# Sums of squares for two l2 norms: from one-column matmuls on TensorE to transposes and reductions on VectorE with a small TensorE fold

### What is the reference?

```python
def _l2norm(t):
    return t * lax.rsqrt(jnp.sum(jnp.square(t), -1, keepdims=True) + RMS_EPS)
...
qkv = jax.nn.silu(_causal_conv(qkv, conv_w)).astype(f32)
q, k, v = jnp.split(qkv, [GDN_KW, 2 * GDN_KW], axis=-1)
q = _l2norm(_heads(q, GDN_HEADS)) * GDN_KEY_DIM ** -0.5
k = _l2norm(_heads(k, GDN_HEADS))
```

### What does the change do?

In slot 32, behind the last convolution tap, VectorE now transposes the squares of q, and then of k, in 32x32 blocks (128x1024 each), and sums every transposed block over its 32 columns (`tensor_reduce`, to 128x32). That leaves the sum over the four 32-partition quarters, which TensorE does with `fold`, a 128x32 selector that adds the quarters: 4 matmuls with 16 columns each, one for each 32 output partitions, to the same place in `pt`. They wait for the VectorE sums, and stand in slot 33 ahead of `grams(0)`, where the 16 matmuls stood in slot 32. `fold` is made once at the start.

```diff
+        sq_sum = sb("sq_sum", [P, 2, 32])
+        fold = sb("fold", [P, 32])
...
                 def ssq():
-                    pe.wait_ge(S["cv_sq"], at("cv_sq", 2))
+                    pe.wait_ge(S["fold"], 1)
+                    pe.wait_ge(S["sq_red"], at("sq_red", 2))
                     pe.wait_ge(S["o_ab"], at("o_ab", 2))
-                    for a in (0, 1):
-                        for t in range(NT):
-                            for h in range(HEADS):
-                                n, c = a * 8 + t * 4 + h, 4 * a + h
-                                ins = pe.matmul(pt[:, 3, n:n + 1], sqr[:, c * SEQ + t * P:c * SEQ + (t + 1) * P], ones[:, 0:1],
-                                                start=True, stop=True)
+                    r = sq_sum[:, :, :].rearrange("p a (h t m) -> p m a t h", h=HEADS, t=NT)
+                    for m in range(4):
+                        d = pt[32 * m:32 * m + 32, 3, 0:16].rearrange("p (a t h) -> p a t h", a=2, t=NT)
+                        ins = pe.matmul(d, fold[:, :], r[:, m, :, :, :], start=True, stop=True)
                     ins.then_inc(S["ssq_mm"], 1)
...
-                    if q == 32:
+                    if q == 33:
                         ssq()
-                    if q == 33:
                         grams(0)
...
+            dve.wait_ge(S["masks"], 1)
+            dve.tensor_reduce(fold[:, :], ident[:, :].rearrange("p (q i) -> p i q", q=4), AX.X, ALU.add).then_inc(S["fold"], 1)
...
+                def sq_part(a):
+                    dve.wait_ge(S["x_affine"], NT * (3 * l + 1))
+                    dve.wait_ge(S["cv_sq"], at("cv_sq", a + 1))
+                    dve.transpose(lnw[:, a, :], sqr[:, a * 1024:(a + 1) * 1024]).then_inc(S["sq_tr"], 1)
+                    dve.wait_ge(S["sq_tr"], at("sq_tr", a + 1))
+                    dve.tensor_reduce(sq_sum[:, a, :], lnw[:, a, :].rearrange("p (b j) -> p b j", j=32), AX.X,
+                                      ALU.add).then_inc(S["sq_red"], 1)
...
                         if q in (30, 31, 32):
                             conv(2, q - 29)
+                        if q == 32:
+                            sq_part(0)
+                            sq_part(1)
```

More of the change, by code:

```diff
@@ L41 @@
     "ln_bn": 12, "ln_mv": 6, "ln_x": 12, "convw": 1, "pad": 1, "sp_arg": 4, "sp_abs": 1, "sp": 1,
-    "lg": 4, "beta1": 1, "beta": 1, "lgu": 8, "ccol": 1, "dec_arg": 1, "fox_b": 2, "nrm_c": 5,
+    "lg": 4, "beta1": 1, "beta": 1, "lgu": 8, "sq_tr": 2, "sq_red": 2, "ccol": 1, "dec_arg": 1, "fox_b": 2, "nrm_c": 5,
     "fox_s": 2, "fox_max": 2, "fox_neg": 2, "fox_rec": 2, "fox_p": 2, "sb_z": 2, "sb_abs": 1, "sb_sp": 1,
@@ L52 @@
 }
-ONCE = ["rows_in", "x_in", "acc_zero", "first_row", "cols_T", "cols", "sc_ready", "pro", "ada", "gate_bc", "ada_in0", "ada_in1",
+ONCE = ["fold", "rows_in", "x_in", "acc_zero", "first_row", "cols_T", "cols", "sc_ready", "pro", "ada", "gate_bc", "ada_in0", "ada_in1",
         "acc_row", "clr", "raw_in0", "raw_in1", "raw_in2", "raw_in3", "raw_in4",
```

### What did one profiled run look like?

One profiled execution on the slowest core, in us unless ns is written; L12 is line 12 of the kernel. 1 busy time (PEld: TensorE's weight loads), 2 busy tenths in 40 slices (PEclk: granted clock), 3 DMA queues, 4 the chain that ended last, 5 costly groups with the idle time before them and its releaser, 6 DMA issues.

```text
span 1384.3 us, 18624 instructions
## 1 busy us (share of the span) xinstructions
PE 1320.7 (95%) x7396; PEld 1102.5 (80%) x7396; DVE 971.7 (70%) x1227; ACT 660.3 (48%) x974; POOL 127.1 (9%) x218
## 2 busy tenths in 40 slices
PE   2899999999999999999999999989999999999996
PEld 2688888798888777888878888879978878788885
DVE  6577765597776767888467877468787667676555
ACT  0544443667744436444344444256775353544431
POOL 6000001000000010001100000100000001100000
PEclk7899999999999999999999999999999999999999
DMA  9688873866555447888549888457656542785550
GB/s 354 213 277 280 278 268 86 272 214 201 169 193 183 139 132 244 281 278 279 200 139 303 275 277 292 144 162 255 216 184 194 184 150 86 245 285 187 191 192 31
DMA packets 194086, 295.24 MB, mean 213 GB/s; under 512 B 14248, under 2 KB 158160, under 8 KB 194000
## 3 DMA queue, kind: packets, MB, share of 16 engines
q1 hardware_dynamic: 173488, 220.57, 47.6%
q0 software_dynamic: 20512, 73.48, 17.6%
HBM read 292.97 MB, written 1.05 MB: 212 GB/s over the span
## 4 chain that ended last, share of the span: by engine, by line
PE 82%; DVE 7%; ACT 4%; issue 2%; DMA 2%; SPq 2%; POOL 1%; POOLq 0%; ACTq 0%; DVEq 0%
PE pg L927 71%; PE pt L952 1%; DVE wlo L1504 1%; PE pt L887 1%; ACT lnw L512 1%; DMA wraw<-in_w_in_dram 1%; SPq L257 1%; DMA wraw<-in_ffn_w_up_dram 1%; ACT whi L530 1%; PE pt L1255 1%; PE pt L1242 1%; PE pt L896 1%; DVE cv L1671 1%; PE pt L1257 1%; SPq L265 1%
## 5 line engine op out<-in xcount | busy, mean ns | idle before, releaser
L1504 DVE TENSOR_TENSOR wlo<-wraw,whi 128x1024 fp32r<-128x1024 f32 (+1 forms) x408 | 480.0, 1202 | 185.3 <-ACT whi L530 185.0
L530 ACT ACTIVATE whi<-wraw 128x1024 fp32r<-128x1024 f32 (+1 forms) x408 | 405.9, 1035 | 223.3 <-PE pg L927 130.9
L927 PE MATMUL pg<-whi,hhi 128*128 128x512 f32 x1024 | 416.2, 406 | 10.4 <-DVE hlo L1492 9.6
L927 PE MATMUL pg<-whi,hlo 128*128 128x512 f32 x1024 | 404.9, 395 | 0.0
L927 PE MATMUL pg<-wlo,hhi 128*128 128x512 f32 x1024 | 404.9, 395 | 0.0
L927 PEld LDWEIGHTS pg<-whi,hhi 128*128 128x128 f32 x1024 | 196.3, 192 | 53.7 <-DVE hlo L1492 11.8
L927 PEld LDWEIGHTS pg<-whi,hlo 128*128 128x128 f32 x1024 | 195.7, 191 | 42.6
L927 PEld LDWEIGHTS pg<-wlo,hhi 128*128 128x128 f32 x1024 | 196.2, 192 | 39.3 <-issue 1.0
L1528 DVE SCALAR_TENSOR_TENSOR acc<-aw,sc,acc 128x1024 f32<-128x1024 f32 x128 | 163.8, 1279 | 0.0
L927 PE MATMUL pg<-whi,athi 128*128 128x512 f32 x352 | 141.0, 401 | 0.0
L927 PE MATMUL pg<-whi,atlo 128*128 128x512 f32 x352 | 139.2, 396 | 0.0
(11 more groups left out here) (322 smaller groups left out, 1333.5 us busy)
## 6 DMA issues: line engine op xcount, KB each, us to landing
wraw<-in_ffn_w_up_dram SPq DMA_DIRECT2D x176, 512.0 KB, 5.7
aw<-in_w_ada_dram POOLq DMA_DIRECT2D x128, 512.0 KB, 4.6
wraw<-in_w_in_dram SPq DMA_DIRECT2D x104, 512.0 KB, 5.1
wraw<-in_ffn_w_down_dram SPq DMA_DIRECT2D x88, 512.0 KB, 4.6
pro<-in_w_ada_dram SPq DMA_DIRECT2D x8, 1024.0 KB, 14.0
wraw<-in_w_branch_dram SPq DMA_DIRECT2D x16, 512.0 KB, 4.3
wraw<-in_w_o_dram SPq DMA_DIRECT2D x16, 512.0 KB, 4.1
lnw<-in_ln_g_dram POOLq DMA_DIRECT2D x5, 512.0 KB, 4.1
```

The costliest lines, as they stand in the source:

```text
L530: act.activation(hi_view(n)[:, 0:size], wraw[:, q, o:o + size], ACT.Copy).then_inc(S["w_hi"], 1)
L927: ins = pe.matmul(out_ap, a[i], b[j], start=first and n == 0, stop=last and n == 2, skip_group_check=group)
L1504: dve.tensor_tensor(lo, a, hi_view(n)[:, 0:size].bitcast(F32), ALU.subtract).then_inc(S["w_lo"], 1)
```

### What were the times without the change?

| | |
|---|---|
| time, median of 3 runs | 1382.29 us (1381.63 to 1386.39) |
| the profiled execution, span | 1384.3 us |
| TensorE (PE) busy | 1320.7 us, 95% |
| VectorE (DVE) busy | 971.7 us, 70% |
| ScalarE (ACT) busy | 660.3 us, 48% |
| share of PE in the chain that ended last | 82% |
| mean granted TensorE clock | 0.971 |

### Did it help?

The edit cost 0.61% of the run time.

The changed kernel took 1392.44 us in the median (1390.66 to 1393.04, 4 runs) against 1383.24 us for the kernel before, ratio 1.0061 with a 95% interval of 1.0043 to 1.008. A second comparison, on another chip and beside the last experiment, gave 1390.58 against 1385.53 us, ratio 1.0039 (1.0021 to 1.0056). So the change costs about 0.4 to 0.6%. The kernels vary by several microseconds from run to run (31 runs of the kernel before on one chip lay between 1380.26 and 1391.29 us), so the place of the loss is read from the traces, and the medians say only whether the whole agrees.

A forecast was written before the change was run, and what follows sets the result against it. TensorE was taken to set the time where the change acts; Gram matrices starting 1.2 and 2.6 us later plus 2 x 2 us of lowered clock gave 7.8 us more, so 1390 us, range 1383 to 1397.

The forecast's parts named there:

- The wait: Ahead of the fold: VectorE's four operations take about 4.9 us behind the last tap; TensorE idles about 7 us.
- The unseen transpose of 128x1024: VectorE's transpose of the squares, in no trace, priced like a reduction of as many elements: 1.21 us, an estimate.
- The fold: TensorE, ahead of the Gram matrices: 4 matmuls, 8 passes at 5.01/32 = 0.16 us, 1.3 us.
- The clock: Half clock after the new idle time costs 2 us behind the Gram matrices' start, in each layer.
- The sum: Gram matrices start 1.2 us later in layer 0, 2.6 in layer 1; with 2 x 2 for the clock, 7.8 us.
- VectorE's load: VectorE's later work fits into its idle time behind the four operations, so nothing is gained back or lost further on.
- The rival: Not slower: transposes and reductions take half the price, both folds 2.4 us earlier, about 1385 us; same 0.40, faster 0.09.

The follow-up runs named there:

- the last experiment: Changed kernel with VectorE's transposes and sums made twice in each layer, the fold waiting for the second: 1397.7 us, ratio 1.0099 to the kernel before.

### Why was the prediction right?

The forecast was 1390 us, slower by 7.8 us; the kernel took 1392.44 us against 1383.24 in one comparison and 1390.58 against 1385.53 in another, and the traces show 6.5 us more where the change acts, from the first square to the end of the second Gram matrices in each layer. The main cause: TensorE stands still for 7.86 us in each layer until VectorE has transposed and summed the squares, and then runs at half clock, which is 4.1 of the 6.5 us, as filler matmuls in the wait showed. With the fold's wait alone taken away and VectorE's work kept, the kernel took 1385.43 us, ratio 1.0008 to the kernel before; with VectorE's sums made twice, the wait grew to 12.68 us and the ratio to 1.0099.

- **The wait.** It was forecast that VectorE could begin only behind the last convolution tap, that its four operations would take 4.9 us, and that TensorE, with one slot of matmuls to do meanwhile, would idle for about 7 us. The four operations ran from 354.74 to 359.64 us, 4.9 us, and the idle time was 7.86 us: counted from the squares, it ended when it was forecast to end and began 0.9 us sooner, since the one-column passes had waited 0.8 us for ScalarE and the matmuls that stand there now do not. The unseen transpose of 128x1024, priced like a reduction at 1.21 us, took 1.24 us.
- **The fold was the mis-sized term.** Its 8 passes were priced at 1.3 us, by the 5.01/32 = 0.16 us of a one-column pass of before. They took 0.31 us, 0.04 us each, so the fold alone put the forecast 2.0 us too high over two layers. The old price held half clock in part (in layer 1 a pass took 3.70/32 = 0.116 us), but the new pass was cheaper still. Old and new differ in their weight loads: 128x128 of squares for each old pass, 128x32 of selector for each new one; the trace gives the loads 192 ns and 139 ns, overlapping. The Trainium skill ("TensorE: Matmul & The Clock Gate", section "LDWEIGHTS (loading the stationary operand)") lets a load grow with its columns; estimated by its formula, 107 ns for 128 columns and 27 ns for 32. The trace agrees in the direction and not in the size, 192 against 139 ns. The passes also differ in moving columns (1 and 16) and in the output partitions (128 and 32), and no run changes one of these alone; which of them makes the new pass cheap is not shown.
- **The clock.** Forecast as 2 us in each layer, behind the start of the Gram matrices. These took 5.26 and 4.35 us, against 2.64 us in each layer before, so 2.6 and 1.7 us more. When 16 filler matmuls kept TensorE at work through the wait, the granted clock stayed at 1.00 and the two stretches lost 4.1 of their 6.5 us, with the wait for the sums as late as ever.
- **The sum.** The Gram matrices started 0.3 and 1.9 us later, counted from the squares, where 1.2 and 2.6 us were forecast, and took 2.6 and 1.7 us more: 6.5 us for a forecast of 7.8. The forecast has a slip of its own: in layer 1 the sums at 1029.2 us and a fold of 1.3 us put the Gram matrices at 1030.5 us, not at the 1030.3 it went on with, so its terms add up to 8.0 us. The fold's 2.0 us too much stand against some 0.5 us too little, in the clock and in the 0.1 us from the last sum to the fold. The mechanism was right; that the total came so close owes a little to errors of opposite sign.
- **VectorE's load.** The forecast that it fits into idle time held: the kernel before, with the same four operations added and nothing reading them, took 1383.95 us beside 1383.83 us, ratio 1.0003 (0.998 to 1.0025).
- **The rival.** A chain of half the price would have ended near the kernel before. The chain was not shorter, but the wait can be filled: with the first Gram matrices, which do not need the sums, put ahead of the fold the kernel took 1384.55 us, ratio 0.9986 (0.9967 to 1.0004).

What remains open: the medians of the variants with filler and with the other order fell some 2 to 3 us further than their stretches explain. Their intervals do not separate this from chance, and the traces show where such differences can come from: the part between the two stretches took 646.9 us in the changed kernel, where 32 one-column passes of another stage were followed by half clock, 638.1 us with filler and 637.6 us with VectorE's sums made twice, where they were not. Why the clock falls there in one execution and not in another is not shown.

### What carries over to other kernels?

Work taken off the busiest engine is worth nothing if that engine then waits for the engine that took it over: compare when the new producer can end, in its fixed order, with when the consumer has run out of other work. Here the four operations were free on VectorE (1.0003 with nothing waiting for them) and cost 6.5 us through the wait and the half clock behind it. Before moving a small matmul, look too for what the consumer could do first, and whether a later wait takes its place: with no wait in front of the fold the kernel was still no faster than before (1.0008), and TensorE waited 4.5 us a layer further on for VectorE, whose chain to the norms' factors then ran through the same four operations.

### What did the runs show of the hardware that was not expected?

- Useless matmuls paid for themselves: with 16 of 128x256 in front of the fold, while it waited for VectorE, the granted clock stayed at 1.00, and the time from the first square to the second Gram matrices fell by 4.1 us over two layers.
- The clock fell during the one-column matmuls of the kernel before although TensorE counts as busy there: 1.00 in 350 to 351 us, 0.72 in the next microsecond, 0.50 in the one after, all 1.00 us busy. The same 32 passes and 12 matmuls took 5.01 + 4.76 us in one layer, 3.70 + 4.45 in the other, and 4.52 + 5.23 in layer 1 of the kernel with only VectorE's work added. In layer 1 of the kernel before the clock was 1.00 during all of the one-column matmuls and fell behind them (0.93 in 1023 to 1024 us, then 0.50); behind another 32 of the kind, near 690 us, it was 0.50 in one execution of the changed kernel and 1.00 in the runs with filler and with the sums made twice. So the same work has more than one price, by where the clock falls from 2.4 to 1.2 GHz.
- VectorE's transpose of 128x1024 in f32 took 1.24 us, as long as a reduction (1.22 us) or an elementwise subtraction (1.22 us) of that size.
